# Attention with negated scores: gate folded into the scaling, compressed branch in items of four query groups

**Profile.** The page is one execution under the profiler, slowest core; times in us unless marked ns, Lnnn a source line. Parts: engine busy times, 40 slices in busy tenths (PEclk is TensorE's granted clock), DMA queues, the critical chain, the costliest instruction groups (busy, mean ns, idle before and its releaser), DMA issues.

```text
span 5055.8 us, 57679 instructions
## 1 busy us (share of the span) xinstructions
PE 4739.6 (94%) x23136; PEld 3733.1 (74%) x23136; DVE 2635.7 (52%) x4869; ACT 2005.4 (40%) x2939; POOL 189.5 (4%) x354
## 2 busy tenths in 40 slices
PE   5998888999988899999999999898999999888999
PEld 2886666778877777788888787366888888655887
DVE  4556554445998766654445443443443443377442
ACT  4566444332336532322223422773322332655321
POOL 0000000000000021200000000000000000000000
PEclk8999999999999999999999999997999999978999
DMA  4112122323437865643333223021333233300232
GB/s 142 61 63 93 64 78 95 125 88 111 138 113 195 209 189 190 189 146 121 121 118 103 95 94 100 22 70 36 99 99 93 96 95 97 116 18 22 96 98 81
DMA packets 269659, 528.24 MB, mean 104 GB/s; under 512 B 149117, under 2 KB 149381, under 8 KB 268753
## 3 DMA queue, kind: packets, MB, share of 16 engines
q1 hardware_dynamic: 109872, 393.37, 24.2%
q0 software_dynamic: 28320, 97.63, 5.9%
q10 hardware_dynamic: 131200, 33.55, 3.0%
HBM read 465.96 MB, written 58.52 MB: 104 GB/s over the span
## 4 chain that ended last, share of the span: by engine, by line
PE 85%; DVE 8%; ACT 4%; issue 3%; DMA 1%; SPq 0%; POOL 0%; DVEq 0%; ACTq 0%; POOLq 0%
PE bank L202 26%; PE bank L204 26%; PE bank L203 25%; PE bank L1297 1%; PE bank L1838 1%; DVE arena L1927 1%; PE bank L1865 1%; PE bank L1850 1%; DVE arena L1521 1%; DVE r L192 1%; PE bank L728 1%; DMA gates_dram<-arena 1%; DVE arena L999 1%; PE bank L1752 0%; ACT L1763 0%
## 5 line engine op out<-in xcount | busy, mean ns | idle before, releaser
L202 PE MATMUL bank<-r,r 128*128 128x512 f32 (+2 forms) x5792 | 2274.5, 393 | 63.1 <-DVE r L279 25.5
L204 PE MATMUL bank<-r,r 128*128 128x512 f32 (+2 forms) x5792 | 2262.4, 391 | 0.0
L203 PE MATMUL bank<-r,r 128*128 128x512 f32 (+2 forms) x5792 | 2255.5, 389 | 0.0
L192 DVE TENSOR_TENSOR r<-arena,r 128x1024 fp32r<-128x1024 f32 (+2 forms) x751 | 902.6, 1207 | 1023.1 <-ACT r L182 1022.7
L202 PEld LDWEIGHTS bank<-r,r 128*128 128x128 f32 x5792 | 1099.4, 190 | 313.7 <-issue 50.9
L182 ACT ACTIVATE r<-arena 128x1024 fp32r<-128x1024 f32 (+2 forms) x751 | 776.1, 1040 | 1269.3 <-PE bank L204 1220.3
L203 PEld LDWEIGHTS bank<-r,r 128*128 128x128 f32 x5792 | 1099.3, 190 | 240.3 <-issue 6.0
L204 PEld LDWEIGHTS bank<-r,r 128*128 128x128 f32 x5792 | 1098.0, 190 | 230.9
L1537 DVE SCALAR_TENSOR_TENSOR arena<-bank,arena 128x512 f32<-128x512 f32 x256 | 188.4, 748 | 172.5 <-PE bank L204 172.2
L1390 ACT ACTIVATE r<-arena 128x512 fp32r<-128x512 f32 x128 | 80.9, 632 | 238.0 <-DVE arena L1571 238.0
L1710 DVE TENSOR_TENSOR arena<-arena,bank 128x512 f32<-128x512 f32 x88 | 60.6, 688 | 210.2 <-PE bank L204 204.4
(11 more groups left out here) (312 smaller groups left out, 3468.4 us busy)
## 6 DMA issues: line engine op xcount, KB each, us to landing
arena<-in_pu_dram SPq DMA_DIRECT2D x128, 512.0 KB, 3.6
arena<-in_pv_dram SPq DMA_DIRECT2D x128, 512.0 KB, 3.8
arena<-in_wf_dram SPq DMA_DIRECT2D x64, 512.0 KB, 3.6
gates_dram<-arena ACTq DMA_DIRECT2D x8, 4096.0 KB, 24.2
arena<-gates_dram POOLq DMA_DIRECT2D x128, 256.0 KB, 3.0
arena<-in_ada_w_dram SPq DMA_DIRECT2D x48, 512.0 KB, 4.6
arena<-in_f1g_dram SPq DMA_DIRECT2D x44, 512.0 KB, 3.5
arena<-in_f1u_dram SPq DMA_DIRECT2D x44, 512.0 KB, 3.5
```

The costliest lines, as they stand in the source:

```text
L192: dve.e.tensor_tensor(lo[:, 0:w], raws[n % NRAW][:, 0:w], hi[:, 0:w].bitcast(F32), ALU.subtract).then_inc(s_lo, 1)
L202: pe.e.matmul(o, l[0], r[0], start=start, stop=False)
L203: pe.e.matmul(o, l[0], r[1], start=False, stop=False)
L204: return pe.e.matmul(o, l[1], r[0], start=False, stop=stop)
```

**Old kernel.**

| | us |
|---|---|
| time, median of 3 runs | 5060.78 (5051.84 to 5065.59) |
| profiled execution, its own time | 5057.59 |
| profiled execution, span of the trace | 5055.8 |
| TensorE busy | 4739.6 (94%) |
| VectorE busy | 2635.7 (52%) |
| ScalarE busy | 2005.4 (40%) |

**Task.**

```python
logits = jnp.einsum('bqgrd,bkgd->bgrqk', qblk, kw) * scale + bias   # banded; NEG outside the band
# sinks join the maximum and the denominator

# compressed branch: 31 compressed keys for all queries
logits = jnp.einsum('bsgrd,bcgd->bgrsc', q, k_c) * scale
logits = jnp.where(cmp_ok, logits, NEG)
e = jnp.exp(logits - jnp.max(logits, axis=-1, keepdims=True)) * cmp_ok
p_cmp = e / jnp.maximum(jnp.sum(e, axis=-1, keepdims=True), TINY)
o_cmp = jnp.einsum('bgrsc,bcgd->bsgrd', p_cmp, v_c)
...
out = gate[..., 0:1] * o_cmp + gate[..., 1:2] * o_slc + gate[..., 2:3] * o_win
```

**Change tried.** The query gains, the bias tables, the masks and a copy of the sinks are negated once at set-up, so that the scores come out negated. The row maximum becomes a row minimum, which serves as the exponential's bias as it is, with scale -1; the negation on VectorE is gone. The gate becomes the second factor of the scaling operation. The compressed branch runs in items of all four query groups (8 items of 4 x 31 keys in place of 32 of 31): add, row minima of four groups, a subtraction with a broadcast operand, exponential without bias, mask, sums, clamp, reciprocal, gate, and a scaling with a broadcast operand. For each r the two compressed items come first, then the 16 others. The number and shapes of TensorE's operations stay.

```diff
-            for j, (nm, sc) in enumerate((("mq", 96 ** -0.5), ("dq", 0.125), ("sq", 0.125), ("nq", 0.125))):
-                t = dve.e.tensor_scalar(gsc[:, j:j + 1], col(nm), sc, None, ALU.mult)
+            for j, (nm, sc) in enumerate((("mq", -96 ** -0.5), ("dq", -0.125), ("sq", -0.125), ("nq", -0.125))):
+                dve.e.tensor_scalar(gsc[:, j:j + 1], col(nm), sc, None, ALU.mult)
+            t = dve.e.tensor_scalar(nsink, col("sink", 0, 8), -1.0, None, ALU.mult)
...
             def act_first(self, act, j):
-                act.wait_ge(self.st, self.count_first(j + 1))
-                if it["cmul"] is None and it["sink"] is None:
-                    act.e.activation(s_, s_, ACTF.Exp, bias=m[:, 2:3], accum_out=m[:, 3:4]).then_inc(self.ex, 1)
-                elif it["cmul"] is None:
-                    act.e.activation(s_, s_, ACTF.Exp, bias=m[:, 2:3], accum_out=m[:, 3:4])
-                    act.e.activation(m[:, 4:5], it["sink"], ACTF.Exp, bias=m[:, 2:3]).then_inc(self.ex, 1)
+                if self.n_first(it):
+                    act.wait_ge(self.st, self.count_first(j + 1))
                 else:
-                    act.e.activation(s_, s_, ACTF.Exp, bias=m[:, 2:3]).then_inc(self.ex, 1)
+                    act.wait_ge(self.mx, self.part_at[j + 1])
+                if it["cmul"] is not None:
+                    act.e.activation(s_, s_, ACTF.Exp).then_inc(self.ex, 1)
+                elif it["sink"] is None:
+                    act.e.activation(s_, s_, ACTF.Exp, scale=-1.0, bias=m[:, 0:1], accum_out=m[:, 3:4]).then_inc(self.ex, 1)
+                else:
+                    act.e.activation(s_, s_, ACTF.Exp, scale=-1.0, bias=m[:, 0:1], accum_out=m[:, 3:4])
+                    act.e.activation(m[:, 4:5], it["sink"][0], ACTF.Exp, bias=m[:, 0:1]).then_inc(self.ex, 1)
...
             def dve_first(self, dve, j):
+                if it["cmul"] is not None:
+                    (prods, bias), = it["parts"]
+                    dve.wait_ge(self.tr, self.turn_at[max(j - len(self.scores) + 1, 0)])
+                    dve.wait_ge(self.sc, self.part_at[j] + 1)
+                    dve.e.tensor_tensor(sb[:, 0:w], banks[self.part_at[j] % 3][:, 0:w], bias, ALU.add).then_inc(self.mx, 1)
+                    dve.wait_ge(self.mx, self.part_at[j + 1])
+                    s3, m4 = sb[:, 0:w].rearrange("p (i c) -> p i c", i=4), m[:, 0:4]
+                    step(dve.e.tensor_reduce(m4, s3, AX, ALU.min))
+                    dve.wait_ge(self.st, n[0])
+                    step(dve.e.tensor_tensor(s3, m4.unsqueeze(2).broadcast_to([128, 4, w // 4]), s3, ALU.subtract))
+                    return
...
-                    dve.e.tensor_tensor_reduce(sb[:, a:a + v], banks[q % 3][:, 0:v], bias, 1.0, NEG * 3, ALU.add, ALU.max,
+                    dve.e.tensor_tensor_reduce(sb[:, a:a + v], banks[q % 3][:, 0:v], bias, 1.0, -NEG * 3, ALU.add, ALU.min,
                                                m[:, p:p + 1]).then_inc(self.mx, 1)
                     a += v
-                dve.wait_ge(self.mx, self.part_at[j + 1])
                 if len(it["parts"]) == 2:
-                    step(dve.e.tensor_tensor(m[:, 0:1], m[:, 0:1], m[:, 1:2], ALU.max))
-                    dve.wait_ge(self.st, n[0])
+                    dve.wait_ge(self.mx, self.part_at[j + 1])
+                    step(dve.e.tensor_tensor(m[:, 0:1], m[:, 0:1], m[:, 1:2], ALU.min))
                 if it["sink"] is not None:
-                    step(dve.e.tensor_tensor(m[:, 0:1], m[:, 0:1], it["sink"], ALU.max))
-                    dve.wait_ge(self.st, n[0])
-                step(dve.e.tensor_scalar(m[:, 2:3], m[:, 0:1], -1.0, None, ALU.mult))
+                    dve.wait_ge(self.mx, self.part_at[j + 1])
+                    step(dve.e.tensor_tensor(m[:, 0:1], m[:, 0:1], it["sink"][1], ALU.min))
 
             def dve_second(self, dve, j):
                 if it["cmul"] is not None:
+                    s3, m4 = sb[:, 0:w].rearrange("p (i c) -> p i c", i=4), m[:, 4:8]
                     step(dve.e.tensor_tensor(sb[:, 0:w], sb[:, 0:w], it["cmul"], ALU.mult))
                     dve.wait_ge(self.sb, n[0])
-                    step(dve.e.tensor_reduce(m[:, 3:4], sb[:, 0:w], AX, ALU.add))
+                    step(dve.e.tensor_reduce(m4, s3, AX, ALU.add))
                     dve.wait_ge(self.sb, n[0])
-                    step(dve.e.tensor_scalar(m[:, 3:4], m[:, 3:4], 1e-30, None, ALU.max))
+                    step(dve.e.tensor_scalar(m4, m4, 1e-30, None, ALU.max))
                     dve.wait_ge(self.sb, n[0])
+                    step(dve.e.reciprocal(m4, m4))
+                    dve.wait_ge(self.sb, n[0])
+                    step(dve.e.tensor_tensor(m4, m4, it["gate"], ALU.mult))
+                    dve.wait_ge(self.sb, n[0])
+                    dve.e.tensor_tensor(s3, s3, m4.unsqueeze(2).broadcast_to([128, 4, w // 4]), ALU.mult).then_inc(self.pr, 1)
+                    return
                 step(dve.e.reciprocal(m[:, 5:6], m[:, 3:4]))
                 dve.wait_ge(self.sb, n[0])
                 if it["gate"] is not None:
-                    step(dve.e.tensor_tensor(m[:, 5:6], m[:, 5:6], it["gate"], ALU.mult))
-                    dve.wait_ge(self.sb, n[0])
-                dve.e.tensor_scalar(sb[:, 0:w], sb[:, 0:w], m[:, 5:6], None, ALU.mult).then_inc(self.pr, 1)
+                    dve.e.tensor_scalar(sb[:, 0:w], sb[:, 0:w], m[:, 5:6], it["gate"], ALU.mult, ALU.mult).then_inc(self.pr, 1)
+                else:
+                    dve.e.tensor_scalar(sb[:, 0:w], sb[:, 0:w], m[:, 5:6], None, ALU.mult).then_inc(self.pr, 1)
...
+        def compressed(g, r):
+            p, h = 64 * g, 4 * g + r
+            return item([([(nq_[p:p + 64, r, natural(i)], kc_[p:p + 64, :], 31) for i in range(4)], cm[:, 0:124])],
+                        [(31 * i, 31, vc[0:31, p:p + 64]) for i in range(4)], (4 + r, g, None), cmul=cm[:, 124:248],
+                        gate=sgc[:, :, 3 * h], ends=(True, False))
...
         att_c = Attention(scores_c, pts_c, small_c,
                           [windowed(g, r, i) for r in range(4) for i in range(4) for g in range(2)]
-                          + [x for r in range(4) for i in range(4) for two in zip(sparse(0, r, i), sparse(1, r, i))
-                             for x in two], att_d)
+                          + [x for r in range(4) for x in [compressed(g, r) for g in range(2)]
+                             + [sparse(g, r, i, j) for i in range(4) for j in range(2) for g in range(2)]], att_d)
```

More of the change, by code:

```diff
@@ L142, in build @@
         mod1 = alloc(32).rearrange("p (n j) -> p n j", j=2)
-        gsc = alloc(4)
+        gsc, nsink = alloc(4), alloc(8)
         fg1 = alloc(8)
@@ L1863, in pe_third @@
                         _, n, v = self.items[j + h]["blocks"][b]
-                        o = banks[6 + pair % 2][64 * h:64 * h + 64, 128 * i:128 * i + 128]
+                        c = 128 * (b if i is None else i)
+                        o = banks[6 + pair % 2][64 * h:64 * h + 64, c:c + 128]
                         t = pe.e.matmul(o, v, self.pts[(j + h) % len(self.pts)][0:n, 128 * b:128 * b + 128],
@@ L1901, in act_third, with n_first @@
                     act.e.activation(dst[pair], by_tile(banks[6 + pair % 2]), ACTF.Copy).then_inc(self.pair, 1)
+            def n_first(self, it):
+                return 2 if it["cmul"] is not None else (len(it["parts"]) == 2) + (it["sink"] is not None)
             def count_first(self, j):
-                return self.step_at + sum((len(it["parts"]) == 2) + (it["sink"] is not None) + 1 for it in self.items[:j])
+                return self.step_at + sum(self.n_first(it) for it in self.items[:j])
             def count_scale(self, j):
-                return self.scale_at + sum((it["sink"] is not None) + 3 * (it["cmul"] is not None) + 1
-                                           + (it["gate"] is not None) for it in self.items[:j])
+                return self.scale_at + sum(5 if it["cmul"] is not None else 1 + (it["sink"] is not None) for it in self.items[:j])
             def dve_first(self, dve, j):
@@ L2322, in windowed @@
                         [(128 * j, 128, vt[:, q0 + j, p:p + 64]) for j in range(i + 1 - q0)], (r, g, i),
-                        sink=col("sink", h))
-        def sparse(g, r, i):
-            p, h, n = 64 * g, 4 * g + r, 128 * (i + 1)
[L2327 to L2334, removed]
+                        sink=(col("sink", h), nsink[:, h:h + 1]))
@@ new lines, in compressed, with sparse @@
+        def compressed(g, r):
[3 more added lines that the diff above has]
+                        gate=sgc[:, :, 3 * h], ends=(True, False))
+        def sparse(g, r, i, j):
+            p, h, n = 64 * g, 4 * g + r, 128 * (i + 1)
+            kk, v0 = ((ks_, 128), (kw_, 256))[j]
+            return item([([(nq_[p:p + 64, r, natural(i)], kk[p:p + 64, 0:n], n)], Tn[:, h, 512 - n:512])],
+                        [(128 * b, 128, vt[:, b, v0 + p:v0 + p + 64]) for b in range(i + 1)], (4 + r, g, i),
```

(7 more changed lines are left out.)

**Forecast.** In the three branches VectorE and TensorE were taken as near a tie, with TensorE the only limit afterwards. Gains of 30, 6, 3 and 2 us sum to 41 us, so 5020 us, 8 times in 10 between 5000 and 5041.

**Effect.** Change in run time: -1.2%.

The changed kernel takes 4997.52 us (median of 4 runs, 4995.8 to 5003.36); the kernel before took 5063.18 us (median of 4 runs, 5051.84 to 5071.2) beside it. The ratio is 0.9875, with a 95% interval of 0.986 to 0.989: 66 us faster. The profiled execution has a span of 4994.0 us in place of 5055.8.

What follows compares the result with a forecast made beforehand.

Steps and rivals of the forecast that it cites:

- 20 us of negations and gate products: Three branches: one negation of 153 ns per item and one 159 ns gate product per gated item go, 20 us of VectorE.
- 30 us of the compressed items: Three branches: 32 compressed items at some 1.5 us, 48 us, become eight at 2.2 us, 17 us of VectorE.
- The step that failed: Three branches: VectorE falls from 116 to about 66 us, TensorE's 120 us is the only limit left; 30 us counted.
- its whole sum of 41: Gain over the four attention stretches: 30 us three branches, 6 windowed, 3 causal, 2 dilated.
- The small terms: Windowed stretch loses 32 negations with their waits, 6 us; causal, near TensorE's limit, 3 us; dilated, bound by TensorE, 2 us.
- The feared other side: Three branches: two long VectorE chains starting each r starve TensorE, its clock falls, ending at 5065 us; slower 0.03.

**Why the direction was right and the size too small.**

The main cause of the gain: VectorE's own chain of dependent steps in the stretch of the three attention branches became 47 us shorter (from 136.0 to 88.8 us, the stretch less its waits for TensorE; the stretch itself went from 151.2 to 98.5 us), and TensorE stood little in the way (VectorE's waits for it went from 15.2 to 9.7 us), because its granted clock rose from 0.76 to 0.98 and the same work took 88 in place of 124 busy us. The kernel went from 5063.18 to 4997.52 us.

Point by point:

- The prediction said that VectorE's busy time would fall by about 50 us in that stretch: 20 us of negations and gate products in the 64 selected and window items, and 30 us of the compressed items. VectorE's own time, which holds the gaps between its dependent steps, fell by 47 us, but its busy time by 39 (118.7 to 79.4 us, not to about 66). Two things were missing. The scaling by two factors takes 60 ns more each, 4 us for 64 items, which the prediction put at nothing. And short operations overlap (a reciprocal started 0.07 us after a negation of 0.15 us), so that their durations don't add up to busy time; the times from start to start fit better. The timeline shows 0.30 us less for an item of 256 columns (1.18 to 0.88 us), at that rate 19 us for 64 items. The compressed items came out as forecast: the six wide operations of a new one took 282 to 289 ns, where 286 had been taken. (Of the nine operations of an old one, taken at 150 to 240 ns, the read-out of the maximum took 83; the 1.5 us for all nine is right.)
- The step that failed was the next one: that TensorE would be left as the only limit with its 120 busy us and "can't give more than the gap between 145 and its 120 us at this clock". The prediction counted 30 us there, and the stretch fell by 52.7: of the 24 us by which its whole sum of 41 fell short of the 64.9 measured in the four stretches, 23 lie in this term. A busy time at a granted clock of 0.76 is not a floor: 878 ns for a score product of 512 columns became 641 ns, and 355 ns for a transpose 291 ns. Of the 98.5 us that were left, 88.8 were VectorE's own time and only 9.7 its waits for TensorE. The prediction named the denser TensorE and its clock in the same sentence, but its 30 us go only 5 beyond the gap of 25.
- That TensorE's time before was no floor was also seen without the change. With every score product of the three branches computed twice the stretch grew by 12 us, though those products had taken 43 us of busy time: the clock rose to 0.84, and TensorE's busy time by only 13 us. With most of the columns of the score and value products left out it shrank by only 11 us (one execution), to 140.4, of which VectorE waited 2.4 us for TensorE: before the change VectorE set the pace.
- Each part of the change alone gave much of it. The batching of the compressed branch alone took the kernel to 5021.87 from 5066.61 us and the stretch to 109.6 us; the turned sign with the folded gate, without the batching, took it to 5027.07 us and the stretch to 128.9 us. VectorE's own time was the same in both, 107 us. The difference lay in its waits for TensorE: 2.1 us at a clock of 0.95 with the batching, 22.1 us at 0.84 without. Why the clock came out higher with the batching the runs don't settle: its passes are fewer and its order is another, and the two were not tried apart.
- That the clock is a cause, and not only a result, was seen in the changed kernel with most of the columns of TensorE's score and value products left out (one execution): VectorE's busy time was nearly the same, 79.8 us, the clock was 0.52, the transposes, left whole, took 426 in place of 291 ns, TensorE was busy 104 of 106 us, and the stretch was 106.1 us, longer than the 98.5 with all of the work. The Trainium skill says (TensorE: Matmul & The Clock Gate, "What's actually happening") that the throttled state is the default and that activity releases it; from before (0.76) to after (0.98), the same work in a shorter stretch, the trace agrees. The cut run is not explained by that sentence: there the clock stayed near the lower level, 1.2 GHz, while the records showed TensorE busy nearly all the time.
- The small terms: the windowed stretch was put at 6 us and gave 5.2, the causal one at 3 and gave 2.3, the dilated one at 2 and gave 4.7 (its clock rose from 0.71 to 0.76).
- The feared other side, a TensorE starved at the start of each of the four rounds and thrown to the lower clock, did not come: VectorE's first step of a compressed item waited 1.9 us for TensorE in all, and the granted clock was 0.66 in the first 5 us of the stretch and 1.00 in every 5 us after.

**What to carry to other kernels.**

Where TensorE's granted clock is below 1, do not take its busy time as a floor for the stretch: subtract from the stretch what the pacing engine waits for it, and compare that engine's own time before and after. A small operation costs what it adds between two dependent ones, about 0.19 us from start to start here, and about a third of that (0.07 us) when nothing waits on it; so cut links of the chain rather than busy time, by folding a factor into a neighbour or by handling four small groups in one instruction. Leaving out TensorE's work can lengthen a stretch when the clock comes out lower, as in the one execution here (106.1 in place of 98.5 us).

**What the runs showed of the hardware.**

- A scaling of a row by two per-partition factors took 60 ns more than by one, at each width that ran: 348 against 289 ns at 128 columns, 548 against 488 at 512. The gate product that it replaced took 159 ns and 0.19 us of the order.
- Subtracting and multiplying with a broadcast operand over 4 x 31 columns took 288 and 289 ns, near the time of the add without one (285).
- One-column VectorE operations that wait for nothing started 0.07 us apart; 128 of them, 19.0 us by their durations, added 7.0 us of busy time and 2.7 us to the stretch. The Trainium skill says (VectorE: DVE Perf Modes, "The DRAIN you can't avoid") that leaving out the semaphores between chained operations saves nothing, and that a next operation that is not held starts earlier; for these short ones the trace agrees with the second. The first was not tried here with short operations: the steps that waited (0.19 us from start to start) depended on each other, and those 0.07 us apart did not.
- With most columns of its score and value products left out, TensorE was granted a clock of 0.51 and 0.52 over a whole stretch, in the second with 104 of 106 us busy (one execution each).
